# The mixer stage of an encoder layer: steps ordered per engine by a plan, five rotating PSUM banks, one exponential per score pair

### What does this kernel compute?

```python
def reference(x, c, ...):
    mod = (silu(c) @ w_ada + b_ada).reshape(bsz, 9, 1024)
    x = sandwich(x, lambda h: swiglu(h, w_gate1, w_up1, w_down1), g_pre1, g_post1, mod[:, 0], mod[:, 1], mod[:, 2], 0.5)
    x = sandwich(x, lambda h: hybrid_mixer(h, w_in, ...), g_pre_mix, g_post_mix, mod[:, 3], mod[:, 4], mod[:, 5], 1.0)
    x = sandwich(x, lambda h: swiglu(h, w_gate2, w_up2, w_down2), g_pre2, g_post2, mod[:, 6], mod[:, 7], mod[:, 8], 0.5)

def swiglu(h, w_gate, w_up, w_down):          # inner width 2816
    return (silu(h @ w_gate) * (h @ w_up)) @ w_down

def sandwich(x, y_fn, g_pre, g_post, shift, scale, gate, weight):
    h = rms_norm(x, g_pre) * (1.0 + scale) + shift
    return x + weight * gate * rms_norm(y_fn(h), g_post)

def hybrid_mixer(h, ...):
    qa, ka, va, qb, kb, vb = split(h @ w_in + b_in)
    oa = band_attention(qa, ka, va, alibi bias, sinks)   # 8 heads of 64, own chunk of 64 and 2 before it
    ob = band_attention(qb, kb, vb, learned bias)        # 8 heads of 64, own chunk and 8 before it
    return concat(rms_norm(oa, g_a), rms_norm(ob, g_b)) @ w_out + b_out
```

### Which lines change?

The class Plan replaces Mix. It lists every step of a half's mixer stage with its engine, a length, the steps that it needs, a rank and the PSUM banks that it takes, and orders the steps of each engine by simulating them: at each moment an idle engine takes the ready step of the best rank. The four engine programs then walk their own lists. Banks 0 to 4 rotate among scores (two banks), fills, transposes and output projections, and the value products collect in banks 5 to 7. One ACT instruction takes the exponential of both score banks. The squared sums of the attention output move from two ACT instructions with an accumulator to two DVE instructions (tensor_tensor_reduce) that write YB. At most 28 of the 40 parts may come before the last score. All 11 pieces of down weights are issued in the mixer stage, after the last value product. TensorE's products, and the bytes loaded, are the same.

```diff
-    PT = [R1b[:, 11264 + i * 512:11264 + (i + 1) * 512] for i in range(6)]
-    PT += [R2b[:, 18512 + i * 512:18512 + (i + 1) * 512] for i in range(4)]
+    PT = [R1b[:, 11264 + i * 1024:12288 + i * 1024] for i in range(3)]
+    PT += [R2b[:, 18512 + i * 1024:19536 + i * 1024] for i in range(2)]
     NPT = 5
...
-    class Mix:
+    LATE_PARTS = 14
+    class Plan:
...
-            early = [("proj", i, g, 1) for i in range(3) for g in range(4)] + [("proj", 4, 0, 1)]
-            early += [("va", 4, 5), ("va", 6, 7), ("vb", 4)]
-            mid = [("vb", t) for t in range(5, TPH)]
-            gus = [("part", g, jj, p) for g in range(NFIRST + 3) for jj in range(2) for p in range(2)]
-            self.step = {}
+            self.todo = {e: [] for e in ("pe", "act", "dve", "pool", "dma")}
+            self.info = {}
+            self.hf = hf
+            self.describe(hf)
+            self.order = {e: [] for e in self.todo}
+            self.bank = {}
+            self.run()
...
+        def describe(self, hf):
+            step, first, n = self.step, self.first, self.n
+            fills = [("proj", i, g, 1) for i in range(3) for g in range(4)] + [("proj", 4, 0, 1)]
+            fills += [("va", 4, 5), ("va", 6, 7)] + [("vb", t) for t in range(4, TPH)]
+            parts = [("part", g, jj, p) for g in range(NFIRST + 3) for jj in range(2) for p in range(2)]
+            self.fills, self.parts = fills, parts
...
+            for k, item in enumerate(items):
+                if k >= 3:
+                    step("pool", ("load", item), 0.7, [last[items[k - 3]]], 1)
+                    step("dma", ("landed", item), 5.5, [("load", item)])
+            for q in range(11):
+                step("pool", ("wd", q), 0.7, [("pv", n - 1)], 4)
+                step("dma", ("wdin", q), 2.8, [("wd", q)])
+            for f in fills:
+                here = [("landed", item_of[f])] if item_of[f] in items[3:] else []
+                if f[0] == "proj":
+                    on = "act" if evac(hf, *f[1:])[0] == "evac_a" else "dve"
+                    step("pe", f, 1.73, here, 3, 1)
+                    step(on, ("evac",) + f[1:], 0.72, [f], 1, 0, f)
+                elif f[0] == "va":
+                    step("pe", f, 1.08, here, 3, 1)
+                    step("dve", ("evac",) + f, 0.6, [f], 1, 0, f)
+                else:
+                    step("pe", f, 1.95, here, 3, 1)
+                    step("act", ("evac",) + f, 0.6, [f], 1, 0, f)
...
+            for f in parts:
+                mods = [(w, m) for w in ("mod_a", "mod_d") for m in range(4)]
+                step("pe", f, 1.73, [("landed", item_of[f])] + mods, 3, 1)
+                g, jj, p = f[1:]
+                if p == 0:
+                    step("act", ("tanh", g, jj), 0.61, [f, prev], 1)
+                    step("dve", ("part_g", g, jj), 0.7, [("tanh", g, jj)], 1, 0, f)
+                else:
+                    step("dve", ("part_u", g, jj), 0.7, [f, ("part_g", g, jj)], 1, 0, f)
+                    prev = ("part_u", g, jj)
+            for s, (m, kind, ko) in enumerate(self.pairs):
...
+                if m + ko >= 4:
+                    need += [("evac", 4, 0, 1)] if kind == "A" else [("evac", 2, g, 1) for g in range(4)]
+                step("pe", ("score", s), 0.86, need, 2, 2)
+                step("act", ("exp", s), 1.06, [("score", s), ("pv", s - NPT) if s >= NPT else None], 0, 0, ("score", s))
+                need = [("exp", s)]
+                if m + ko >= 4:
+                    need.append(("evac", "va", (m + ko) // 2 * 2, (m + ko) // 2 * 2 + 1) if kind == "A" else ("evac", "vb", m + ko))
+                if s == first[m] and m:
+                    need.append(("fin", m - 1))
+                step("pe", ("pv", s), 0.29, need, 1)
...
-            where = {v: k for k, v in self.step.items() if k[0] in ("out0", "out1")}
-            self.fills = []
-            s = 0
-            while early or mid or gus or s < self.n + 15:
-                row = []
-                if s in where:
-                    row.append((where[s][0], where[s][1]))
-                room = (2 if hf == 0 and s < self.first[4] else 1) - len(row)
-                while room > 0:
-                    if early:
-                        row.append(early.pop(0))
-                    elif mid and s >= self.first[4]:
-                        row.append(mid.pop(0))
-                    elif gus and s > self.step["back", 3]:
-                        row.append(gus.pop(0))
-                    room -= 1
-                if s == self.first[4] - 1:
-                    row += early
-                    early = []
-                self.fills.append(row)
-                s += 1
-            self.slots = len(self.fills)
-            n = 0
-            self.bank = {}
-            for s, row in enumerate(self.fills):
-                for fill in row + [("back", m) for m in range(TPH) if self.step["back", m] == s]:
-                    self.bank[fill] = (5, 6)[n % 2] if s < self.n else (5, 6, 0, 1)[n % 4]
-                    n += 1
-
...
+                step("dve", ("fin", m), 2.6, [("pv", first[m + 1] - 1), ("back", m - 2) if m >= 2 else None], 0)
+                step("dve", ("onsq", m), 1.5, [("fin", m)], 1)
+                step("pool", ("onroot", m), 1.1, [("onsq", m)], 0)
+                step("dve", ("scale", m), 1.05, [("onroot", m), ("turn", m - 1) if m else None], 0)
+                step("pe", ("turn", m), 0.46, [("scale", m)], 0, 1)
+                step("dve", ("oht", m), 1.25, [("turn", m)], 0, 0, ("turn", m))
+                for hh in range(2):
+                    step("pe", ("out", m, hh), 1.95, [("oht", m)], 0, 1)
+                    step("act", ("osq", m, hh), 0.82, [("out", m, hh)], 0)
+                    step("dve", ("ogate", m, hh), 0.72, [("osq", m, hh)], 0, 0, ("out", m, hh))
+                step("pool", ("oroot", m), 1.4, [("osq", m, 1)], 0)
+                step("dve", ("oadd", m), 1.3, [("ogate", m, 1), ("oroot", m)], 0)
+                step("act", ("fsq", m), 1.28, [("oadd", m)], 1)
+                step("pool", ("froot", m), 1.1, [("fsq", m)], 0)
+                step("dve", ("pre", m), 0.78, [("froot", m)], 0)
+                step("pe", ("back", m), 0.46, [("pre", m)], 0, 2)
+                step("act", ("mod_a", m), 1.85, [("back", m)], 0, 0, ("back", m, "a"))
+                step("dve", ("mod_d", m), 1.38, [("back", m)], 0, 0, ("back", m, "d"))
+        def run(self):
+            info, n = self.info, self.n
+            end = {}
+            free_at = {e: 0.0 for e in self.todo}
+            hop = {"pe": 0.15, "act": 0.12, "dve": 0.12, "pool": 0.12, "dma": 1.5}
+            pool = {b: 0.0 for b in range(5)}
...
+            parts_from = [None]
+            now = 0.0
+            left = sum(len(v) for v in self.todo.values())
...
+            def choose(kind, banks):
+                idle = [b for b in sorted(pool) if pool[b] <= now + 1e-9]
+                if kind == "score":
+                    pairs = [[b, b + 1] for b in idle if b + 1 in idle]
+                    return min(pairs, key=lambda v: (v[0] % 2, max(pool[v[0]], pool[v[1]])), default=None)
+                if len(idle) < banks:
+                    return None
+                idle.sort(key=lambda b: ((b ^ 1) in idle and b < 4, pool[b]))
+                return sorted(idle[:banks])
...
+            def worth(engine, name, t):
+                rank = info[name][3]
+                if engine != "pe":
+                    return (rank + t, t)
+                s = next_score()
+                if name in self.fills:
+                    k = self.fills.index(name)
+                    behind = k < 13 and k + 1 < 14.0 * (s + 1) / self.first[4]
+                    return (1.5 if behind else 3, t)
+                if name in self.parts:
+                    k = self.parts.index(name)
+                    if parts_from[0] is None:
+                        parts_from[0] = s
+                    share = (s - parts_from[0]) / max(1, n - parts_from[0])
+                    behind = s < n and k < (len(self.parts) - LATE_PARTS) * share
+                    if s < n and k >= len(self.parts) - LATE_PARTS + 2:
+                        return None
+                    return (1.5 if behind else 3, t)
+                return (rank, t)
+            while left:
+                issued = False
+                for engine in self.todo:
+                    if free_at[engine] > now + 1e-9:
+                        continue
+                    best = None
+                    seen = set()
+                    for name in self.todo[engine]:
+                        kind = "fill" if name in self.fills else name[0]
+                        if engine in ("pe", "pool", "dma") and kind in seen and kind in ("score", "pv", "fill", "part", "load", "wd", "landed", "turn", "out", "back"):
+                            continue
...
+                            continue
```

(164 more changed lines are left out.)

234 lines of the change are left out of this document (120 added, 114 removed).

### What did one profiled run look like?

How to read it: one execution, slowest core, us unless ns; L and a number is a source line. 1 busy time by engine, 2 the same in 40 slices (tenths; PEclk the granted TensorE clock), 3 DMA queues, 4 the chain that set the end, 5 groups by cost and what they waited for, 6 DMA issues and landing times.

```text
span 1418.0 us, 20330 instructions; the slowest of 8 cores (1414.2 to 1418.0 us)
## 1 busy us (share of the span) xinstructions
PE 1278.1 (90%) x7361; PEld 606.1 (43%) x7501; DVE 515.4 (36%) x916; ACT 448.5 (32%) x904; POOL 197.2 (14%) x394
## 2 busy tenths in 40 slices
PE   2789899999788887999999999999978789699997
PEld 2344344444434433444444444444444344244443
DVE  2137428952444442212441121443243345212122
ACT  3241112334565521112431111333556564011101
POOL 3011103310111120102220000111011113000000
PEclk9999999999999998999999999999999899899999
DMA  9996999584321395883567666007231047949311
GB/s 174 189 185 109 170 158 167 100 148 68 81 46 31 57 157 100 142 164 112 162 174 138 113 110 105 1 1 134 46 61 31 1 61 124 158 68 163 53 60 59
DMA packets 32089, 148.16 MB, mean 104 GB/s; under 512 B 3274, under 2 KB 8567, under 8 KB 20344
## 3 DMA queue, kind: packets, MB, share of 16 engines
q0 software_dynamic: 26128, 129.64, 52.6%
q1 hardware_dynamic: 5864, 17.22, 3.5%
HBM read 258.36 MB, written 8.40 MB: 188 GB/s over the span
## 4 chain that ended last, share of the span: by engine, by line
PE 77%; DMA 9%; DVE 6%; issue 4%; ACT 2%; POOL 1%; DVEq 0%; ACTq 0%; another core or an unknown queue 0%; POOLq 0%
PE psall L428 21%; PE psall L409 15%; PE psall L404 15%; DMA RING<-w_gu 7%; PE psall L497 6%; PE psall L539 6%; PE psall L558 4%; PE psall L586 2%; DMA R<-w_adat 2%; PE psall L511 2%; PE psall L621 1%; PE psall L381 1%; DVE X L1151 1%; PE psall L597 1%; DVE HT L1145 1%
## 5 line engine op out<-in xcount | busy, mean ns | idle before, releaser
L428 PE MATMUL psall<-R 128*128 128x512 bf16 x1379 | 304.0, 379 | 1.5
L404 PE MATMUL psall<-HT,RING 128*128 128x512 bf16 x907 | 218.2, 381 | 8.4 <-DMA RING<-w_gu 5.4
L409 PE MATMUL psall<-HT,RING 128*128 128x512 bf16 x910 | 217.6, 379 | 1.0
L944 DVE TENSOR_TENSOR R<-SG,psall 128x512 bf16<-128x512 f32 x136 | 93.3, 687 | 331.2 <-PE psall L409 314.2
L428 PEld LDWEIGHTS psall<-R 128*128 128x128 bf16 x1408 | 137.1, 98 | 161.9
L732 ACT ACTIVATE SG<-psall 128x512 f32<-128x512 f32 x136 | 81.2, 597 | 362.9 <-PE psall L404 341.0
L539 PE MATMUL psall<-HT,RING 128*128 128x512 bf16 x622 | 155.1, 403 | 29.0 <-DMA RING<-w_gu 24.5
L404 PEld LDWEIGHTS psall<-HT,RING 128*128 128x128 bf16 x928 | 90.8, 98 | 117.2 <-issue 9.6
L409 PEld LDWEIGHTS psall<-HT,RING 128*128 128x128 bf16 x928 | 90.8, 98 | 109.6 <-issue 0.3
L850 ACT ACTIVATE R<-psall 128x512 bf16<-128x512 f32 x202 | 109.4, 595 | 56.6 <-PE psall L597 34.6
L539 PEld LDWEIGHTS psall<-HT,RING 128*128 128x128 bf16 x640 | 62.9, 102 | 109.6 <-issue 49.1
(11 more groups left out here) (141 smaller groups left out, 1092.0 us busy)
## 6 DMA issues: line engine op xcount, KB each, us to landing
RING<-w_gu POOLq DMA_DIRECT2D x53, 1024.0 KB, 10.1
R<-w_down POOLq DMA_DIRECT2D x44, 512.0 KB, 17.8
RING<-w_in POOLq DMA_DIRECT2D x10, 1024.0 KB, 8.7
RING<-w_adat POOLq DMA_DIRECT2D x8, 1024.0 KB, 12.9
out<-X SPq DMA_DIRECT2D x16, 512.0 KB, 2.6
R<-w_adat POOLq DMA_DIRECT2D x6, 1024.0 KB, 16.7
R<-w_gu POOLq DMA_DIRECT2D x5, 1024.0 KB, 71.6
X<-x POOLq DMA_DIRECT2D x8, 512.0 KB, 35.9
```

What stands on the lines that cost most here:

```text
L404: ins = e.matmul(PS[bG][:], lhsT=rb[:, k, jj * 128:(jj + 1) * 128], rhs=HT[:, k, tb * 512:(tb + 1) * 512], start=(k == 0), stop=(k == 7))
L409: ins = e.matmul(PS[bU][:], lhsT=rb[:, k, 256 + jj * 128:256 + (jj + 1) * 128], rhs=HT[:, k, tb * 512:(tb + 1) * 512], start=(k == 0), sto ...
L428: ins = e.matmul(PS[b0 + hh][:], lhsT=AT[:, t // 4, j, (t % 4) * 128:(t % 4 + 1) * 128], rhs=WD[:, j, hh * 512:(hh + 1) * 512], start=(j = ...
L944: e.tensor_tensor(out=AT[:, tb, g % 11 * 2 + jj, :], in0=SG[:, i % 2, :], in1=PS[(i % 3) * 2 + 1][:], op=ALU.mult).then_inc(*done("mul", h ...
```

### What were the times without the change?

| | before |
|---|---|
| time, median of 3 runs | 1419.74 us (1419.07 to 1419.91) |
| the profiled execution's own time | 1419.54 us |
| its span, slowest core | 1418.0 us (cores 1414.2 to 1418.0) |
| PE busy | 1278.1 us (90%) |
| DVE busy | 515.4 us (36%) |
| ACT busy | 448.5 us (32%) |
| POOL busy | 197.2 us (14%) |
| chain that ended last | PE 77%, DMA 9%, DVE 6%, issue 4%, ACT 2% |

### What happened to the run time?

The edit saved 5.6% of the run time.

| | before | after |
|---|---|---|
| time, median | 1419.83 us (1419.07 to 1420.05) | 1340.18 us (1336.98 to 1341.65) |
| ratio, 95% interval | | 0.9437 (0.9419 to 0.9454) |
| profiled execution, span | 1418.0 us | 1335.4 us |
| half 0: first score to last value product / from there to FFN 2 | 164.4 / 73.8 us | 162.8 / 29.6 us |
| half 1: the same | 183.1 / 76.5 us | 178.9 / 36.3 us |

The change took 79.7 us off, 5.6%. (The profiled execution after is the fastest of its four, 1336.98 us, so the spans differ by 82.6 us.) In what follows "slots" is the stretch from a half's first score to its last value product, and "tail" the stretch from there to the first gate product of FFN 2. After the change the same products are at other lines: scores L750, L755 and L761, value products L785, parts L703, output projection L722, exponentials L965, gate and up products of FFN 2 L568 and L573.

The account below looks back on a forecast made before the run. TensorE was taken as the bound, not kept full in the mixer stages. About 32 us of idle time in the slots, 17 us in the tails and 9 us of clock sum to 58 us, 1420 to 1362 us, range 1338 to 1394 us.

Parts of the forecast that it names:

- What bounds the stage: Mixer stages: TensorE bounds but is not kept full; VectorE and ScalarE, busy 40 to 54% of the slots, are no limit.
- Idle time among the scores: Two stretches of slots: rotating banks and fills taken where a chain is late return 60% of 53.5 us, about 32 us.
- The tails: Where only parts are left: spreading up to 28 of 40 parts over the slots brings w_gu loads earlier, about 17 us.
- The clock: Slots and tails: a fuller TensorE keeps its clock; some 27 us of full speed lost, 9 us of it taken.
- What was not in the sum: Tails: 11 pieces of down weights now compete with the last loads; no size was given.
- The way to the other side: Strictly ordered engine lists hold banks and TensorE before late steps, a microsecond per 16 tiles: about 1436 us; slower 0.06.

### Why was the prediction right, and where its sizes were off?

The forecast was 1362 us, range 1338 to 1394 us, and faster at 0.91; the time is 1340.18 us, in the range near its fast end. The main cause of the 79.7 us is that TensorE hardly waits any more in the two mixer stages: from first score to FFN 2 they take 90.2 us less, about 66.9 us of it idle time and 23.3 us the price of a lower clock, and 7.8 us are given back in FFN 2 of half 0. Two things took the waits away, under an order for each engine that a small simulation makes ("the plan"). One is rotating banks, where scores, fills and transposes take turns on five PSUM banks: the changed kernel with scores held to banks 0 and 1 took 1373.87 us. The other is that more of FFN 2's gate and up products ("parts") are done among the scores: with 14 to 15 of 40 there instead of 26 it took 1379.56 us.

- **What bounds the stage: right.** The forecast had TensorE as the bound with idle time in it, and ScalarE and VectorE with room. After the change TensorE is busy for 161.1 of 162.8 us and 174.0 of 178.9 us of the two stretches from first score to last value product, and giving ScalarE its old work back (two exponentials for a pair, squared sums) left the time at 1342.6 us, no measured difference from 1340.2 us.
- **Idle time among the scores: too small.** It forecast that 60% of 53.5 us would come back, 32 us. Cut at the last value product the idle time was 48.4 us and is 6.6 us: 41.8 us came back, 86%. The forecast's own stretches, cut at round times, reached 30 and 25 us into the tails, but 48.4 of their 53.5 us lay among the scores, so the cut is not what was off; the 60% is. The forecast priced the waits that it could name (27 us for the exponential) and gave no reason for taking 60% of the idle time rather than nearly all. What it missed is that the pieces of the change work on one another. Rotating banks put into the old order brought 14.2 us and left 37.4 us idle; taken out of the changed kernel they cost 32.7 us (79.7 less 47.0). In the old order TensorE then waited for other late steps instead, and the plan without rotating banks stood before the exponential again, for 28.3 us.
- **The tails (last value product to FFN 2): too small as well.** Forecast 17 us of 24.0 us idle. Idle time there went from 31.0 to 5.9 us, 25.1 us; 7.0 of the 31.0 us lay outside the two 40 us stretches that the forecast read. The cause is the one that the forecast named: 26 of the 40 parts (gate and up products of FFN 2 for the first four tiles) are done among the scores instead of 12, and so their w_gu loads are too, at a DMA share that was lower there than the forecast read, 0.27 and 0.23. Delaying the parts again, everything else as changed, cost 38.4 us of the gain (1379.6 us) and brought 45.6 us of waits for w_gu, a cost that also holds what all 11 pieces of down weights ahead of those loads did; doing only the parts earlier, in the old order, gave 28.5 us.
- **The clock: the term most out of size.** Forecast 9 us, measured 23.3 us as busy time that the same products no longer need. The granted clock says about the same: by its mean in the four stretches some 24.0 us of full speed were lost before and 1.8 us after (an estimate, each stretch times what its clock lacks to 1). The forecast had read 27 us of lost full speed from the granted clock and then counted most of it as falling into idle time. But the clock is low just behind a wait, when the engine is busy again: 8 matmuls took 3.57 us behind a wait of 5.27 us, and 1.89 us ahead of it. The Trainium skill, TensorE: Matmul & The Clock Gate, section "HAM oscillation — how this bites in real kernels", describes matmuls that start at half clock each time after a wait for a DMA; the trace agrees, in the 3.57 against 1.89 us.
- **What was not in the sum.** The forecast named the down weights as competitors of the last loads but gave them no price. All 11 pieces go out before FFN 2 now, three of them ahead of the next w_gu load; TensorE waits 5.3 us for it, and the stretch from there to the next mixer stage is 7.8 us longer. Holding three pieces back into FFN 2, as before the change, gives 1331.0 us, 9.7 us faster than the change by the ratios, of which 7.5 us are seen in that stretch. The Trainium skill, DMA: Bandwidth & Descriptors, section "Two DMAs through the same engine are not ordered", says that descriptors of one queue start in order on an engine. The trace is in line with it: the load took 18.3 us from issue to landing behind the three pieces, and 10.6 us without them.
- **The way to the other side did not come.** It said that engines which take their lists strictly in order would hold TensorE before late steps, for about 1436 us. The changed kernel has 1.7 and 4.9 us of idle time among its scores, so these lists were followed nearly without a wait.

How the gain divides. Each row but the last is one profiled run of a kernel that has only some of the change, against 1420.87 us for the kernel before, run beside it; single runs of one kernel lay up to 5.0 us apart here:

| order | score banks | parts before the last score | gain |
|---|---|---|---|
| old | rotating | 12 | 14.2 us |
| old | fixed | 26 | 28.5 us |
| plan | fixed | 26 | 47.0 us |
| plan | rotating | 14 to 15 | 41.3 us |
| plan | rotating | 26 | 79.7 us (against 1419.83 us) |

So no single piece is the cause. The plan's order is worth 18.5 us with fixed banks and 26 parts (47.0 less 28.5), and 27.1 us with rotating banks and late parts (41.3 less 14.2); the plan's rows also have the single exponential, the moved squares and the 11 pieces of down weights. The order alone, with fixed banks and late parts, and the old order with rotation and early parts together weren't tried. If the two simply added up, the old order with both would gain 42.7 us (14.2 + 28.5, an estimate), but the plan's rows show that they needn't add up. So how much of the last row is the plan's own stays open.

### What carries over to other kernels?

Look at idle time by stage, with the stage cut at events (last score, first product of the next stage), and fill an early stage with the work whose loads would crowd a later one: 14 of the parts moved forward in each half did not lengthen the stretches of scores, and made the tails 84 us shorter together. Spare buffers and a better order are to be tried together: rotating banks in the old order gave 14.2 us, and the plan with its early parts but fixed banks 47.0 us, of 79.7 us. When loads move, look at what was queued ahead of the next one that the bound engine needs; three transfers of 0.5 MB each in the wrong place cost 9.7 us by the ratios.

### What did the runs show of the hardware?

The long waits of TensorE cost more than they lasted. The same products of the two mixer stages took 418.5 us busy at granted clocks of 0.89 to 0.97, and 395.2 us at 0.95 to 1.00. With late parts, two waits of 9.1 and 15.5 us brought the tail's mean clock to 0.83, and 32 matmuls took 9.98 us where the changed kernel does 48 of the same in 10.52 us. So a wait taken away gave back more than its own length. It need not be one long wait: with scores held to banks 0 and 1, TensorE was busy for 31.8 of the 40 us from 380 to 420 us, no single wait was longer than 1.70 us, and the granted clock was 0.79. A lone wait of 0.96 us between full stretches, in the kernel with three pieces of down weights held back, cost nothing more: the 16 matmuls behind it took 3.61 us, as 16 of them do at full speed (3.62 us for the next 16).
